# Own-token units in one piece of eight blocks, and 15 raw weight buffers in layer 1

## The chip, the cores and the metric

The kernel runs on all 8 cores of one Trainium2 chip. Each core computes 128 of the 1024 tokens and loads every weight it needs itself; no data passes between cores. The metric is the device time in microseconds of the slowest core, lower is better. The times shown are medians of several executions; the profile is of one more execution.

## What is computed

Two layers over a sequence of 1024 tokens of width 1024, in float32:

```python
def reference(x, ...):
    for layer in range(DEPTH):                      # DEPTH = 2
        i = layer // 2
        h = rms_norm(x, norm_mix[layer])
        if layer % 2 == 0:
            y = conv_rwkv_mixer(h, w_in_ab[i], ..., w_out_ab[i])   # gated conv | RWKV-7 state update
        else:
            y = swa_sink_mixer(h, w_qkv[i], ..., w_o[i])           # windowed attention with sinks
        x = x + y
        x = x + squared_relu_mlp(rms_norm(x, norm_mlp[layer]), mlp_up[layer], mlp_down[layer])
    return x

def squared_relu_mlp(h, w_up, w_down):
    return jnp.square(jax.nn.relu(h @ w_up)) @ w_down
```

The RWKV-7 mixer carries a state over the tokens, so each core runs it over a window of 8 chunks of 128 tokens that ends with its own tokens.

## The kernel before

All engines run straight-line programs written out by hand and tied together by semaphores; nothing is reordered by a scheduler. The weights are cut into 189 units of 128 x 1024 numbers (512 KB). A unit is loaded by SyncE (`load_unit`, L337) into a raw buffer `w_raw`, split by ScalarE into a rounded high part `w_hi` (`split_hi`, L382) and by VectorE into the remainder `w_lo` (`split_lo`, L387), and multiplied by TensorE (PE), which needs three products of the parts. Units 18 to 34, the own-token units, are not split: they are loaded into `w_own` and multiplied in plain float32 (L599).

The units in order are: 0 to 17 the RWKV inputs of the whole window (two halves of 9), 18 to 34 the inputs that only the core's own tokens need, 35 to 42 the output projection of layer 0, 43 to 74 and 75 to 106 its MLP up and down (`FIRST["up0"]` is 43), 107 to 116 the attention inputs (`FIRST["qkv"]` is 107), 117 to 124 the attention's output projection (`FIRST["wo"]`), 125 to 156 and 157 to 188 the MLP of layer 1.

**The chunk bodies.** From 115 to 460 us the program runs `body_pe`, `body_act`, `body_dve` and `body_pool` for n = 0 to 8. A body inverts a 128 x 128 triangular system for one chunk, level by level: PE makes small products, ScalarE or VectorE takes them out of PSUM, PE goes on with the result. In `body_pe` there are 13 places, `dense_pe(t, n, 0)` to `dense_pe(t, n, 12)`, called points here, where blocks of a dense unit are put between two steps of that chain. `dense_plan` says which blocks stand at which point. Units 10 to 17 fill every point of bodies 0, 1 and 2 with one or two blocks. The own-token units follow from body 3: four blocks at one point, four at the next, then one point without dense work, and so on to body 6, point 10. A unit's product is taken out of PSUM by VectorE at the point where it is complete (`dense_dve`, `own_dve`) and worked on by GpSimd (`dense_pool`, `own_pool`). Body 7 has no dense work. What follows some of the points is, in body 3:

- point 0: the state's products (L941) and level 0 (L874)
- point 1: the low-rank products (L760) and the state sums (L966)
- point 2: level 0's second product (L874), the row products (L897)
- point 3: level 1 (L874), more row products
- points 5 to 8: levels 1 to 3 with transposes between (L874, L913)
- point 10: the products of the 64-row blocks (L1066), point 11: L1082, which waits for three VectorE copies (the last is L1312), point 12: L1098, which waits for a ScalarE copy (L1182)

**Layer 1 by tokens.** `wo_pe` and `token_mlp_pe` run units 117 to 188 through `token_unit` (L1896): six matrix products of 512 columns each, with the core's tokens held in the array and the weights streamed. Between them PE transposes the squared up results (L1923), which ScalarE (relu, L1961) and GpSimd (square, L2045) make.

**The loads.** SyncE issues loads in the order of the units, and each one waits on its turn: a load into a raw buffer waits until the unit that had this buffer before is split (`w_lo`). Units from 35 on rotate through six raw buffers (`RAW_SLOTS`), so unit u waits for the split of unit u - 6. ScalarE and VectorE split three units ahead of the one that PE is at (`ahead`), and there are four split buffers, so the split of unit u also waits until PE is done with unit u - 4. During the attention proper (scores, softmax, values, from 664 to 692 us) no unit is multiplied and none is split. The attention needs one small transfer of its own, which GpSimd issues: it copies the keys to the other 64 partitions (`k_both_halves`, L1751).

The raw buffers' places in SBUF are `RAW_AT` in KB; `hidden` is the MLP's intermediate of layer 0 (89 to 137 KB), of which layer 1 uses a part.

Of the kernel before, what the change touches and what calls it, by code (L numbers as in the profile page):

```python
# [10 lines left out]
F32 = mybir.dt.float32  # L11
# [6 lines left out]
KD = D // P  # L18
# [97 lines left out]

RAW_SLOTS = ((0, 1), (1,), (2, 3, 4, 5, 0, 1))
SPLIT_SLOTS = ((0, 1), (0, 1), (2, 3, 0, 1))  # L120


def phase(u):
    return 0 if u < IN_BODIES else 1 if u < PHASE1 else 2


def unit_slots():

    raw_last, split_last, uses, plan = {}, {}, {}, []
    for u in range(N_UNITS):  # L130
        if FIRST["own"] <= u < PHASE1:
            plan.append(None)
            continue
        p = phase(u)
        n = u - (0, IN_BODIES, PHASE1)[p]
        raw, split = RAW_SLOTS[p][n % len(RAW_SLOTS[p])], SPLIT_SLOTS[p][n % len(SPLIT_SLOTS[p])]
        plan.append((raw, split, raw_last.get(raw), split_last.get(split), uses.get(raw, 0)))
        raw_last[raw], split_last[split] = u, u
        uses[raw] = uses.get(raw, 0) + 1
    return plan  # L140
# [9 lines left out]

def dense_plan():

    work, done, rest = {}, {}, False
    u, k = IN_BODIES, 0
    for n in range(LATE + 1):
        for point in range(len(STEPS_PRE)):
            if u == PHASE1:
                return work, done
            if rest:
                rest = False  # L160
                continue
            last = min(KD, k + (STEPS_PRE[point] if u < FIRST["own"] else 4))
            work[n, point] = (u, k, last)
            k = last
            if k == KD:
                done[n, point] = u
                rest = FIRST["own"] <= u
                u, k = u + 1, 0
    assert u == PHASE1
    return work, done  # L170


def hybrid_trunk(nc, xw, weights, vectors, lora, consts, out):
    base = 16512

    def at(name, shape, kb, dt=F32):
        return nc.alloc_sbuf_tensor_at(name, [P] + shape, dt, offset=base + int(kb * 1024))
# [14 lines left out]
    YA = at("conv_out", [4, L], 30)  # L192
    KV = at("k_v", [8, S], 89)

    RAW_AT = (33, 37, 57, 61, 65, 69)
    SPLIT_AT = ((41, 49), (45, 53), (73, 81), (77, 85))
    WR = [at(f"w_raw{j}", [1024], kb) for j, kb in enumerate(RAW_AT)]
    WH = [at(f"w_hi{j}", [1024], kb, F32R) for j, (kb, _) in enumerate(SPLIT_AT)]
# [41 lines left out]


    HD = at("hidden", [FF, 2, L], 89, F32R)
    H2 = at("h", [KD, 2, L], 137, F32R)
    M2 = at("mixed", [KD, 2, L], 149, F32R)
    SQX = at("squares", [KD, L], 161)
# [29 lines left out]
    with ExitStack() as ctx:  # L275
# [50 lines left out]
        def weight_index(u):  # L326
            return u if u < N_PRE else u - N_PRE

        def load_unit(sp, u):
            raw, _, before, _, _ = plan[u]  # L330
            if before is not None:
                sp.wait_ge(w_lo, splits_upto(before))
            if PHASE1 <= u < PHASE1 + 4:
                sp.wait_ge(unit_done, FIRST["own"])
            elif PHASE1 <= u < PHASE1 + len(RAW_SLOTS[2]):
                sp.wait_ge(unit_done, PHASE1)
            sp.dma_start(WR[raw][:, :], weights[weight_index(u)]).then_inc(raw_in[raw], 16)  # L337

        def load_own(sp, n):
# [35 lines left out]
        def split_hi(act, u):  # L375
            raw, slot, _, before, use = plan[u]
            act.wait_ge(raw_in[raw], 16 * use + 16)
            if before is not None:
                act.wait_ge(unit_done, before + 1)
            elif phase(u) == 2:  # L380
                act.wait_ge(unit_done, PHASE1)
            nc.scalar.copy(WH[slot][:, :], WR[raw][:, :]).then_inc(w_hi, 1)  # L382

# [308 lines left out]
        def bank(n):  # L692
            return PS[:, n, :].rearrange("p (a m) -> p a m", m=P)
# [1232 lines left out]
        def token_mlp_pe(t):  # L1926
            u0 = FIRST["up1"]
            for i, (n, p) in enumerate(UP_ORDER):
                if p == 0 and n >= 2:
                    t.wait_ge(u_relu, n - 1)  # L1930
                t.wait_ge(h1_lo, 4 if p < 2 else 8)
                token_unit(t, u0 + i, lambda j, part: H2[:, 2 * p + j, part, 0:OWN], B_UP[n % 2], p == 0, p == 3)
                if i == 1:
                    x2_transposes_pe(t, 1)
                if i - 3 in UP_LAST:
                    up_transposes_pe(t, UP_LAST.index(i - 3))
            for i, (half, p) in enumerate(DN_ORDER):
                if p % 4 == 0:
                    t.wait_ge(u_lo, 2 * (p // 4) + 2)
                token_unit(t, u0 + FF + i, lambda j, part: HD[:, 2 * p + j, part, 0:OWN], B_WO[half], p == 0, p == 15)  # L1940
                if i == 2:
                    up_transposes_pe(t, 7)

# [18 lines left out]

        def up_hi_act(act, n):
            act.wait_ge(u_tr, n + 1)
            nc.scalar.copy(HD[:, 4 * n:4 * n + 4, 0, 0:OWN], bank(B_HT[n % 2])).then_inc(u_hi, 1)

        def token_act(act, sp):
            for i in range(KD + 2 * FF):
# [31 lines left out]

        def up_lo_dve(dve, n):
            dve.wait_ge(u_hi, n + 1)
            nc.vector.tensor_tensor(HD[:, 4 * n:4 * n + 4, 1, 0:OWN], bank(B_HT[n % 2]),
                                    HD[:, 4 * n:4 * n + 4, 0, 0:OWN].bitcast(F32), ALU.subtract).then_inc(u_lo, 1)

        def result_dve(dve, half, parts):
            w = HALF // parts
# [282 lines left out]
```

## Time and profile before

| | |
|---|---|
| median of 3 executions | 815.27 us (808.71 to 818.41) |
| the profiled execution's own time | 813.04 us |
| its span, slowest core (core 7) | 811.2 us |
| spans of the 8 cores | 799.0 to 811.2 us |
| PE, VectorE, ScalarE, GpSimd busy | 87%, 66%, 50%, 22% of the span |
| moved by DMA | 108.4 MB, mean 134 GB/s |

The profiled execution is timed as a whole (813.04 us); the span is what lies between the first and the last instruction of its slowest core, and all rows are of that core unless they name another. PE is the busiest engine, but a share over the whole span is an average over stages that are bound by different things, so the stages are read one by one. "PEclk" is the share of TensorE's full clock that was granted: 1.0 is 2.4 GHz, 0.5 is 1.2 GHz, and a number between is a mean over time at either.

### The profile page before, as it was taken

How to read it: one execution, taken by the hardware profiler on the slowest of the kernel's cores; microseconds unless marked ns; L12 is line 12 of the kernel's file. 1: busy time of each engine (PE TensorE's matmuls, PEld its weight loads, DVE VectorE, ACT ScalarE, POOL GpSimd, SP SyncE). 2: the span in 40 equal slices, each digit the busy share in tenths (PEclk: the TensorE clock that was granted, in tenths of full speed). 3: DMA queues.
4: the chain of work that ended last, by engine and by line, in shares of the span. 5: the costliest groups of instructions: out<-in, count | busy, mean ns of one | idle time of the engine just before them, and what ended most of it. 6: DMA issues, size and time to landing. Idle time of an engine off the chain costs nothing.

```text
span 811.2 us, 23911 instructions; the slowest of 8 cores (799.0 to 811.2 us)
## 1 busy us (share of the span) xinstructions
PE 708.1 (87%) x9470; PEld 610.3 (75%) x9470; DVE 532.6 (66%) x822; ACT 405.2 (50%) x743; POOL 175.8 (22%) x194
## 2 busy tenths in 40 slices
PE   2796839999999999988978889999999985898997
PEld 1575727777788888776767789999999873676765
DVE  3893475666666456655642478888666784788876
ACT  5523324344434333443304257777555566687764
POOL 3430002251332303222400014222000432012100
PEclk9997959999999789999986789999999995999999
DMA  8530120102122112310210336877777560599996
GB/s 245 159 101 31 52 67 26 32 30 68 42 104 73 52 42 81 93 70 3 60 36 2 105 105 208 242 234 226 239 232 236 178 213 1 167 301 325 318 334 215
DMA packets 32493, 108.40 MB, mean 134 GB/s; under 512 B 3424, under 2 KB 5728, under 8 KB 32384
## 3 DMA queue, kind: packets, MB, share of 16 engines
q1 hardware_dynamic: 32176, 105.99, 41.7%
q8 instruction: 77, 1.26, 0.6%
q0 software_dynamic: 208, 0.88, 0.4%
q14 instruction: 32, 0.26, 0.1%
HBM read 106.24 MB, written 0.52 MB: 132 GB/s over the span
## 4 chain that ended last, share of the span: by engine, by line
PE 65%; DVE 12%; DMA 9%; issue 7%; ACT 4%; SPq 2%; POOL 1%; DVEq 0%; ACTq 0%; POOLq 0%
PE ps L414 13%; DMA w_raw<-weights 9%; PE ps L596 6%; PE ps L599 6%; PE ps L416 6%; PE ps L874 5%; PE ps L452 3%; DVE w_lo L387 3%; PE ps L1896 3%; PE ps L941 2%; PE ps L918 2%; ACT w_hi L382 2%; PE ps L913 1%; PE ps L760 1%; PE ps L1098 1%
## 5 line engine op out<-in xcount | busy, mean ns | idle before, releaser
L387 DVE TENSOR_TENSOR w_lo<-w_raw,w_hi 128x1024 fp32r<-128x1024 f32 x172 | 214.1, 1251 | 81.8 <-ACT w_hi L382 80.6
L382 ACT CAST w_hi<-w_raw 128x1024 fp32r<-128x1024 f32 x172 | 180.0, 1050 | 103.0 <-PE ps L452 36.7
L414 PE MATMUL ps<-h,w_hi 128*128 128x384 f32 (+1 forms) x296 | 83.7, 360 | 0.0
L416 PE MATMUL ps<-h,w_lo 128*128 128x192 f32 (+1 forms) x296 | 72.9, 246 | 0.0
L414 PE MATMUL ps<-hidden,w_hi 128*128 128x384 f32 x256 | 72.9, 359 | 0.0
L452 PE MATMUL ps<-h_first_half,w_hi 128*128 128x512 f32 x144 | 50.5, 435 | 20.4 <-DVE h_first_half L484 17.3
L416 PE MATMUL ps<-hidden,w_lo 128*128 128x192 f32 x256 | 64.1, 250 | 0.0
L416 PEld LDWEIGHTS ps<-h,w_lo 128*128 128x128 f32 x296 | 57.6, 195 | 0.0
L414 PEld LDWEIGHTS ps<-h,w_hi 128*128 128x128 f32 x296 | 56.6, 191 | 0.1
L599 PE MATMUL ps<-own_x,w_own 128*128 128x196 f32 x272 | 55.4, 348 | 0.2
L452 PEld LDWEIGHTS ps<-h_first_half,w_hi 128*128 128x128 f32 x144 | 29.1, 210 | 30.5 <-issue 25.0
L416 PEld LDWEIGHTS ps<-hidden,w_lo 128*128 128x128 f32 x256 | 48.9, 191 | 0.0
L414 PEld LDWEIGHTS ps<-hidden,w_hi 128*128 128x128 f32 x256 | 48.0, 188 | 0.0
L599 PEld LDWEIGHTS ps<-own_x,w_own 128*128 128x128 f32 x272 | 46.2, 197 | 2.4 <-issue 1.6
L596 PE MATMUL ps<-h_second_half,w_hi 128*128 128x512 f32 x128 | 44.9, 433 | 0.6 <-DVE stage_in_bodies L549 0.5
L1896 PE MATMUL ps<-w_hi,hidden 128*128 128x512 f32 x128 | 42.3, 399 | 2.1 <-DVE w_lo L387 2.1
L1896 PE MATMUL ps<-w_hi,h 128*128 128x512 f32 x128 | 42.4, 398 | 1.7 <-DVE h L1996 1.5
L1111 ACT COPY diag_y<-ps 128x256 f32<-128x256 f32 x32 | 11.9, 372 | 58.8 <-PE ps L874 58.7
L1349 POOL TENSOR_TENSOR diag_x<-diag_mt,constants 128x768 f32<-128x768 f32 x8 | 14.5, 1811 | 116.9 <-DVE diag_inv_t L1226 116.9
L1207 DVE TENSOR_TENSOR diag_inv<-diag_inv,ps 128x256 f32<-128x256 f32 x32 | 13.4, 420 | 38.0 <-PE ps L874 37.8
L461 ACT COPY hi_lo_part<-ps 128x192 f32<-128x192 f32 (+1 forms) x58 | 18.1, 312 | 33.9 <-PE ps L416 29.5
L1116 ACT COPY token_major<-ps 128x512 f32<-128x512 f32 x24 | 14.0, 585 | 40.2 <-PE ps L913 40.2
(321 smaller groups left out, 1575.8 us busy)
## 6 DMA issues: line engine op xcount, KB each, us to landing
w_raw<-weights SPq DMA_DIRECT2D x172, 512.0 KB, 5.0
w_own<-weights SPq DMA_DIRECT2D x17, 512.0 KB, 3.8
x_first_half<-xw SPq DMA_DIRECT2D x4, 512.0 KB, 11.6
x_second_half<-xw SPq DMA_DIRECT2D x2, 1024.0 KB, 18.1
own_x<-xw SPq DMA_DIRECT2D x2, 392.0 KB, 6.0
constants<-consts POOLq DMA_DIRECT2D x1, 768.0 KB, 9.6
residual<-xw SPq DMA_DIRECT2D x1, 768.0 KB, 6.1
lora_w<-lora SPq DMA_DIRECT2D x1, 512.0 KB, 19.7
```

The lines of the kernel that those rows point to most:

```text
L382: nc.scalar.copy(WH[slot][:, :], WR[raw][:, :]).then_inc(w_hi, 1)
L387: nc.vector.tensor_tensor(WL[slot][:, :], WR[raw][:, :], WH[slot][:, :].bitcast(F32), ALU.subtract).then_inc(w_lo, 1)
L414: nc.tensor.matmul(pair, WH[slot][:, w], both(k), start=first and k == 0, stop=False, skip_group_check=True)
L416: m = nc.tensor.matmul(acc_hi(a, n), WL[slot][:, w], both(k)[:, 0], start=False, stop=last and k == KD - 1, skip_group_check=True)
L452: m = nc.tensor.matmul(PS[:, acc_bank(a), :], ww[slot][:, w], H[half][:, k, part], start=k == 0 and ww is WH and part == 0, stop=k == KD - ...
L461: nc.scalar.copy(dst, acc_lo(a, n)).then_inc(lo_part, 1)
L596: m = nc.tensor.matmul(PS[:, 7, :], ww[slot][:, w], H[1][:, k, part], start=k == 0 and ww is WH and part == 0, stop=k == KD - 1 and ww is WL)
L599: m = nc.tensor.matmul(PS[:, 7, 0:LX], WO[(u - FIRST["own"]) % len(WO)][:, w], OX[k // 4][:, k % 4], start=k == 0, stop=k == KD - 1)
L874: m = MM(block_bank(bank_n, 32)[quarter(q), h], left[quarter(q), h], right[quarter(q), h], start=True, stop=True)
L918: m = MM(PS[:, B_Z, RH * h:RH * h + RH], nt(h), TOK[:, 2, RH * h:RH * h + RH], start=False, stop=True, skip_group_check=True)
L941: m = MM(PS[:, B_M[1], RH * h:RH * h + RH], TIT[:, h], ZZ[:, RH * h:RH * h + RH], start=True, stop=True)
L1896: m = nc.tensor.matmul(PS[:, bank_n, :], operand(j, part), w[slot][:, cols], start=first and j == 0 and part == 0 and w is WH, stop=last a ...
```

## The change

Two edits, and what they need.

The own-token units: all eight blocks of a unit stand at one point, and two points without dense work follow. The unit still takes three points, so the next one starts where it did; it is complete one point earlier, and VectorE's and GpSimd's work on it moves one point earlier too.

The raw buffers: from unit 117 on the loads rotate through 15 buffers, nine new ones first and then the old six. The new ones lie where earlier stages had their data. Six of them are free once the output projection of layer 0 is through, three once its MLP is, and two waits of SyncE say so. The split buffers are as before. The part of `hidden` that layer 1 uses is laid out by token without gaps (`hidden_by_token`, 89 to 121 KB), so that the three buffers at 125 to 137 KB don't overlap it.

```diff
-RAW_SLOTS = ((0, 1), (1,), (2, 3, 4, 5, 0, 1))
+RAW_SLOTS = ((0, 1), (1,), (2, 3, 4, 5, 0, 1), (6, 7, 8, 9, 10, 11, 12, 13, 14) + tuple(range(6)))
 def phase(u):
-    return 0 if u < IN_BODIES else 1 if u < PHASE1 else 2
+    return 0 if u < IN_BODIES else 1 if u < PHASE1 else 2 if u < FIRST["wo"] else 3
...
 def dense_plan():
-    work, done, rest = {}, {}, False
+    work, done, rest = {}, {}, 0
...
             if rest:
-                rest = False
+                rest -= 1
                 continue
-            last = min(KD, k + (STEPS_PRE[point] if u < FIRST["own"] else 4))
+            last = min(KD, k + (STEPS_PRE[point] if u < FIRST["own"] else KD))
             work[n, point] = (u, k, last)
             k = last
             if k == KD:
                 done[n, point] = u
-                rest = FIRST["own"] <= u
+                rest = 2 if FIRST["own"] <= u else 0
...
-    RAW_AT = (33, 37, 57, 61, 65, 69)
+    RAW_AT = (33, 37, 57, 61, 65, 69, 6.75, 11, 21, 25, 29, 202, 125, 129, 133)
...
     HD = at("hidden", [FF, 2, L], 89, F32R)
+    HDT = at("hidden_by_token", [FF, 2, OWN], 89, F32R)
...
             elif PHASE1 <= u < PHASE1 + len(RAW_SLOTS[2]):
                 sp.wait_ge(unit_done, PHASE1)
+            if u == FIRST["wo"]:
+                sp.wait_ge(unit_done, FIRST["up0"])
+            elif u == FIRST["wo"] + 6:
+                sp.wait_ge(unit_done, FIRST["qkv"])
             sp.dma_start(WR[raw][:, :], weights[weight_index(u)]).then_inc(raw_in[raw], 16)
...
-                token_unit(t, u0 + FF + i, lambda j, part: HD[:, 2 * p + j, part, 0:OWN], B_WO[half], p == 0, p == 15)
+                token_unit(t, u0 + FF + i, lambda j, part: HDT[:, 2 * p + j, part], B_WO[half], p == 0, p == 15)
```

On PE, at the start of body 3 (the `own_x` rows are the blocks of unit 18 at points 0 and 1, then of unit 19 at points 3 and 4; `own_x` is the core's own tokens in two tiles of four blocks), the order before is:

```order
L599 MATMUL ps<-own_x_84,w_own_86 128x196 x4
L941 MATMUL ps<-z_part,tri_inv_t 128x64 x8
L874 MATMUL ps<-diag_inv,diag_x 32x32 x32
L599 MATMUL ps<-own_x_85,w_own_86 128x196 x4
L760 MATMUL ps<-decay_aaa_in,lora_w 128x128 x8
L966 MATMUL ps<-token_major 64x64 x8
L966 MATMUL ps<-u_part,token_major 64x64 x8
L874 MATMUL ps<-diag_y,diag_inv_t 32x32 x32
L897 MATMUL ps<-a_r_b_k_dec 128x128 x8
L599 MATMUL ps<-own_x_84,w_own_87 128x196 x4
L874 MATMUL ps<-diag_inv,diag_x 32x32 x32
```

The same place of the changed kernel, whose lines stand seven further down and whose buffers have other numbers:

```order
L606 MATMUL ps<-own_x_93,w_own_95 128x196 x4
L606 MATMUL ps<-own_x_94,w_own_95 128x196 x4
L948 MATMUL ps<-z_part,tri_inv_t 128x64 x8
L881 MATMUL ps<-diag_inv,diag_x 32x32 x32
L767 MATMUL ps<-decay_aaa_in,lora_w 128x128 x8
L973 MATMUL ps<-token_major 64x64 x8
L973 MATMUL ps<-u_part,token_major 64x64 x8
L881 MATMUL ps<-diag_y,diag_inv_t 32x32 x32
L904 MATMUL ps<-a_r_b_k_dec 128x128 x8
L606 MATMUL ps<-own_x_93,w_own_96 128x196 x4
L606 MATMUL ps<-own_x_94,w_own_96 128x196 x4
```

The second four blocks moved up past two steps of the chain, and the steps behind points 1 and 2 now follow each other without dense work.

On SyncE, the loads of units 116 to 123 before (the first number in a name is the raw buffer):

```order
L337 DMA w_raw5_62<-weights 128x1024
L337 DMA w_raw0_57<-weights 128x1024
L337 DMA w_raw1_58<-weights 128x1024
L337 DMA w_raw2_59<-weights 128x1024
L337 DMA w_raw3_60<-weights 128x1024
L337 DMA w_raw4_61<-weights 128x1024
L337 DMA w_raw5_62<-weights 128x1024
L337 DMA w_raw0_57<-weights 128x1024
```

And the loads of units 116 to 127 in the changed kernel:

```order
L344 DMA w_raw5_62<-weights 128x1024
L344 DMA w_raw6_63<-weights 128x1024
L344 DMA w_raw7_64<-weights 128x1024
L344 DMA w_raw8_65<-weights 128x1024
L344 DMA w_raw9_66<-weights 128x1024
L344 DMA w_raw10_67<-weights 128x1024
L344 DMA w_raw11_68<-weights 128x1024
L344 DMA w_raw12_69<-weights 128x1024
L344 DMA w_raw13_70<-weights 128x1024
L344 DMA w_raw14_71<-weights 128x1024
L344 DMA w_raw0_57<-weights 128x1024
L344 DMA w_raw1_58<-weights 128x1024
```

The order of the units is the same; a buffer comes round after 15 loads where it came round after six.

## Rows read from the trace of the kernel before

**Rows 1.** Spans and mean granted clock of two cores, the fastest and the slowest.
```profile
core 2: 799.0 us, clock 0.944
core 7: 811.2 us, clock 0.931
```
**Rows 2.** Stretches: length, busy PE, PEld, DVE, ACT, POOL, clock, DMA share, GB/s.
```profile
665.00:692.00 27.00, 14.65 (x88) 8.47 (x84) 13.72 (x41) 15.02 (x48) 5.86 (x4) 0.68 0.05 20
729.00:808.00 79.00, 73.87 (x322) 56.22 (x320) 64.80 (x57) 54.02 (x58) 7.65 (x5) 1.00 0.93 306
```
**Rows 3.** The chain that ended last, from 725 us on, by line.
```profile
by line: DMA w_raw<-weights 50.2%; DVE w_lo L387 14.0%; issue 11.8%; PE ps L1896 10.2%; ACT w_hi L382 7.5%; DVE hidden L2003 2.2%; DVE result L2011 0.6%; DVEq L275 0.5%; ACT hidden L1965 0.3%; DVEq L386 0.1%; ACTq L379 0.1%; SPq L332 0.1%; 
```
**Rows 4.** Waits from 692 us to the end: total us, times, longest.
```profile
ACT w_hi L382 <- DMA w_raw<-weights: 20.5, 35, 1.5
...
PE ps L1923 <- POOL up_squares L2045: 2.7, 3, 1.6
PE ps L1896 <- DVE w_lo L387: 2.1, 6, 0.5
```
**Rows 5.** ScalarE's splits by line, 729.7 to 803.7 us: count, busy us, mean ns, idle.
```profile
L382 ACT CAST w_hi<-w_raw 128x1024 fp32r<-128x1024 f32 x47 | 49.4, 1053 | 22.4 <-DMA w_raw<-weights 20.5 <-PE ps L1896 1.8
```
**Rows 6.** Timeline of ScalarE: start, us, what; the first and last of those 47.
```profile
729.80 1.05 ACT L382 CAST w_hi<-w_raw 128x1024 fp32r<-128x1024 f32 x1 [1.61 <-PE ps L1896]
...
803.59 1.05 ACT L382 CAST w_hi<-w_raw 128x1024 fp32r<-128x1024 f32 x1 [0.18 <-DMA w_raw<-weights]
```
**Rows 7.** Timeline of PE in the token units.
```profile
692.44 0.47 PE L1896 MATMUL ps<-w_hi,mixed 128*128 128x512 f32 x1 [1.84 <-DVE mixed L1865]
...
750.99 0.63 PE L1923 MATMUL ps<-constants,up_squares 128*128 128x128 f32 x4 [1.63 <-POOL up_squares L2045]
...
759.27 0.62 PE L1896 MATMUL ps<-w_hi,hidden 128*128 128x512 f32 x2
...
762.00 0.62 PE L1896 MATMUL ps<-w_hi,hidden 128*128 128x512 f32 x2
```
**Rows 8.** Line L1896: durations in ns, first and last start in us.
```profile
L1896 PE MATMUL ps<-w_hi,hidden x128: 387/389/478, 758.8 to 807.6; 128*128 128x512 f32 x128
```
**Rows 9.** The page's costliest groups: VectorE's splits.
```profile
L387 DVE TENSOR_TENSOR w_lo<-w_raw,w_hi 128x1024 fp32r<-128x1024 f32 x172 | 214.1, 1251 | 81.8 <-ACT w_hi L382 80.6
```
**Rows 10.** Timeline of PE: four own-token blocks, and what follows them.
```profile
237.22 1.57 PE L599 MATMUL ps<-own_x,w_own 128*128 128x196 f32 x8
238.63 1.89 PE L941 MATMUL ps<-z_part,tri_inv_t 128*128 128x64 f32 x16
```
**Rows 11.** Timeline of PE: waits behind points without dense work, bodies 3 to 6.
```profile
271.33 1.11 PE L1082 MATMUL ps<-half_y_and_inv,mt 64*64 64x64 f32 x16 [1.30 <-DVE tri_inv_t L1312]
...
305.28 0.74 PE L874 MATMUL ps<-diag_inv,diag_x 32*32 32x32 f32 x64 [0.27 <-DVE diag_inv L1207]
...
332.61 1.16 PE L897 MATMUL ps<-a_r_b_k_dec 64*128 64x128 f32 x16 [0.87 <-DVE mt L1196]
...
359.01 1.11 PE L1098 MATMUL ps<-tri_inv_t,half_y_and_inv 64*64 64x64 f32 x16 [0.53 <-ACT half_y_and_inv L1182]
...
369.79 1.14 PE L904 MATMUL ps<-a_r_b_k_dec 64*128 64x256 f32 x8 [0.46 <-DVE state_in L1216]
```
**Rows 12.** Timeline of PE: own-token blocks around the ends of bodies 3 and 4.
```profile
272.81 2.36 PE L599 MATMUL ps<-own_x,w_own 128*128 128x196 f32 x8
...
289.84 1.90 PE L599 MATMUL ps<-own_x,w_own 128*128 128x196 f32 x8
...
317.18 1.59 PE L599 MATMUL ps<-own_x,w_own 128*128 128x196 f32 x8
...
327.69 1.59 PE L599 MATMUL ps<-own_x,w_own 128*128 128x196 f32 x8
```
**Rows 13.** Timeline of GpSimd: the copies of the keys.
```profile
654.62 1.13 POOL L1751 DMA_DIRECT2D k_both_halves<-k_both_halves  x2 [2.46 <-DVE k_both_halves L1728]
```
**Rows 14.** Timeline of PE: the first scores.
```profile
663.96 2.87 PE L1771 MATMUL ps<-k_both_halves,q 64*128 64x192 f32 x32
```

More of the change, by code:

```diff
@@ L134, in unit_slots @@
         p = phase(u)
-        n = u - (0, IN_BODIES, PHASE1)[p]
-        raw, split = RAW_SLOTS[p][n % len(RAW_SLOTS[p])], SPLIT_SLOTS[p][n % len(SPLIT_SLOTS[p])]
+        n = u - (0, IN_BODIES, PHASE1, FIRST["wo"])[p]
+        raw = RAW_SLOTS[p][n % len(RAW_SLOTS[p])]
+        slots = SPLIT_SLOTS[min(p, 2)]
+        split = slots[(u - (0, IN_BODIES, PHASE1)[min(p, 2)]) % len(slots)]
         plan.append((raw, split, raw_last.get(raw), split_last.get(split), uses.get(raw, 0)))
@@ L379, in split_hi @@
                 act.wait_ge(unit_done, before + 1)
-            elif phase(u) == 2:
+            elif phase(u) >= 2:
                 act.wait_ge(unit_done, PHASE1)
@@ L1964, in up_hi_act @@
             act.wait_ge(u_tr, n + 1)
-            nc.scalar.copy(HD[:, 4 * n:4 * n + 4, 0, 0:OWN], bank(B_HT[n % 2])).then_inc(u_hi, 1)
+            nc.scalar.copy(HDT[:, 4 * n:4 * n + 4, 0], bank(B_HT[n % 2])).then_inc(u_hi, 1)
         def token_act(act, sp):
@@ L2002, in up_lo_dve @@
             dve.wait_ge(u_hi, n + 1)
-            nc.vector.tensor_tensor(HD[:, 4 * n:4 * n + 4, 1, 0:OWN], bank(B_HT[n % 2]),
-                                    HD[:, 4 * n:4 * n + 4, 0, 0:OWN].bitcast(F32), ALU.subtract).then_inc(u_lo, 1)
+            nc.vector.tensor_tensor(HDT[:, 4 * n:4 * n + 4, 1], bank(B_HT[n % 2]),
+                                    HDT[:, 4 * n:4 * n + 4, 0].bitcast(F32), ALU.subtract).then_inc(u_lo, 1)
         def result_dve(dve, half, parts):
```

## The prediction

> **What bounds the kernel now.** First the spans of the cores: the slowest, core 7, takes 811.2 us at a mean granted clock of 0.931, the fastest 799.0 us at 0.944 [rows 1]. All eight run the same program, so up to 12 us between them is no matter of the order of work. The sum below is made against the profiled execution's own 813.04 us; the median of the three runs shown is 815.27 us, 2.2 us above it, and I carry the sum over by its ratio.
>
> Next, the stretches. From 665 to 692 us, in the attention, the DMA engines are nearly still: share 0.05 of their time, 20 GB/s. From 729 to 808 us, in the token units of layer 1, they are at 0.93 and 306 GB/s, and PE is busy for 73.87 of 79 us at full clock [rows 2]. PE looks like the bound there, but its busy time hides short stalls. The chain of waits for this stretch says that half of it (50.2%) is weight transfers and only 10.2% the products of L1896 [rows 3]. The waits say where they bite: ScalarE's split waits 20.5 us, 35 times, for a raw buffer to arrive [rows 4]. From the 47 splits of the last 47 units, the first at 729.80 and the last at 803.59 us [rows 5, 6], the pace is 73.79 / 46 = 1.604 us per unit. PE needs less: two units of six products go from 759.27 to 762.00 us, 1.365 us each [rows 7]. So from unit 142 on the transfers set the pace, while the attention before it left them idle. ScalarE (1.053 us a split) and VectorE (1.251 us) could both follow PE's pace [rows 5, 9].
>
> In the chunk bodies nothing of this holds. The own-token units stand from 237 us, and PE waits there only briefly, behind points without dense work [rows 11]. Four blocks take 238.63 - 237.22 = 1.41 us [rows 10], a unit twice that.
>
> **The raw buffers.** Before, unit u's transfer waits for the split of unit u - 6. Splits run three units ahead of PE, so when the attention begins units up to 119 are split, and transfers up to 119 + 6 = 125 are out: 9 of the 72 token units. After, they wait for unit u - 15, so transfers up to 134 are out, 18 units. The nine more need 9 x 1.604 = 14.4 us, which the 27 us of rows 2 hold. SyncE's two new waits cost nothing: unit 117's turn comes only when unit 116's buffer is split free, which needs PE past unit 106, and both conditions are older or as old.
>
> From 692 us, 54 transfers are left, 54 x 1.604 = 86.6 us, so the last lands some us after 779 us. PE starts at 692.44 us [rows 7] and starts its last product at 807.6 us [rows 8]; without transfer stalls it is still past 795 us when it wants the last unit. The lead of 18 units, 18 x 1.604 = 28.9 us, shrinks by 1.604 - 1.365 = 0.24 us per unit, 12.9 us over 54 units: it never runs out. The transfers stop being the bound, and PE is.
>
> What PE gets back: in the stretch of the 46 intervals it needs 46 x 1.365 = 62.8 us for products and five groups of transposes at up to 0.63 us (one of them in [rows 7]), 3.2 us, together 66.0 us. It took 73.8 us, so at most 7.8 us come back. From below: the waits that rows name outright, 2.7 us for the squares, whose relu stands behind a late split on ScalarE, and 2.1 us for `w_lo` [rows 4], 4.8 us, to which the restart of the product pipeline after each wait comes. I take **-7.0 us**, near the upper end, because the difference of paces counts whole stalls and the waits only their idle part. This gain lies on every core, since all load the same bytes.
>
> The keys' copy on GpSimd's queue now meets a full weight queue. It is issued at 654.62 us and the scores start at 663.96 us [rows 13, 14], 9.3 us later; two transfers of 48 KB behind even three weight transfers (4.8 us) fit. Cost 0; if not, the scores start later by the excess. The new layout of `hidden` changes no instruction's count or size: 0.
>
> **The own-token units.** The work on PE is the same. What changes is cover. Before, of three points two had 1.41 us of dense work and one none; now one has 2.82 us and two have none. 17 points lose their cover, one per unit. Work ahead of a point covers the chain only up to the step that starts at it, so 2.82 us at one point don't help the two behind. What a bare point costs is read from the points that are bare already, in whichever body: behind point 3, 0.87 us for the masked products (lost cover in body 4); behind point 12, 0.53 us (body 4); behind point 2, 0.46 us (body 5); between two levels with a transpose alone between them, 0.27 us (points 7, 5 and 7 of bodies 3, 5 and 6: 0.81 us) [rows 11]. The other eleven (points 1, 4, 6, 9 and 10 mostly) have two groups of products between the step and the one that needs it, or the keys' norms, and I take 0 for them. Sum: 0.87 + 0.53 + 0.46 + 0.81 = **+2.7 us**. The bound above: all 17 at the mean of the five rows, (1.30 + 0.27 + 0.87 + 0.53 + 0.46) / 5 = 0.69 us, makes 11.7 us. The bound below is 0, if what a row shows was a late neighbour and not the chain; a gain is possible only through the clock. The moved VectorE step (product out of PSUM) stands ahead of steps that wait for PE work behind the piece anyway, so nothing queued behind it is held longer; 0. GpSimd's part follows it, with the next point to run in; 0.
>
> **The clock.** Core 7 ran from 272.81 to 289.84 us at half clock (four blocks took 2.36 us there), from point 12 of body 3 to point 2 of body 4: 17.03 us. The same steps one body later, with as many dense pieces, took 327.69 - 317.18 = 10.51 us [rows 12]. So a spell like this costs 6.5 us. It began right after PE's wait of 1.30 us behind a bare point 11 [rows 11]. After the change that wait stays and point 10 ahead of it is bare too, which speaks for a spell on more cores; but a full 2.82 us of dense work then stands at point 12, which speaks for a short one. The Trainium skill (Perfetto Trace Analysis, Matmul Optimizations) says that matmuls should "execute back-to-back in batches", since the engine's power follows its use. By that rule the pieces of eight hold the clock better than pieces of four, and the term would be negative. The rows show only that a spell followed a stretch with few dense products, and the change makes those stretches longer. I take **0**, between -6.5 us (the spell goes) and +6.5 us (the slowest core has one more).
>
> **The sum.** 813.04 - 7.0 + 2.7 + 0 = 808.7 us on the profiled execution's scale, 0.5% faster; on the median's scale 808.7 / 813.04 x 815.27 = **811 us**.
>
> **Rivals.**
> - The own-token stage gets no slower, or gains through the clock. For it: eleven of 17 bare points cost nothing even in my own count, and the long spell of core 7 (6.5 us) may go. Against: another core is then the slowest, so I let it give at most 4 us. 813.04 - 7.0 + (0 to -4) = 806 to 802, on the median's scale 808 to 804 us.
> - Slower: the half-clock spells multiply. Its place is the ends of bodies 3 to 5, where after the change three steps of the chain stand between two dense pieces, where two stood. For it: the spell of rows 12 began in such a place. Against: it was one spell in four bodies on the slowest core, and the dense piece behind it is now twice as long. It decides when the slowest core has two more spells of 6.5 us: 813.04 - 7.0 + 2.7 + 13 = 821.7, on the median's scale 824 us. One more gives 817.5 us and is no verdict.
> - The tail's gain does not come: with transfers out of the way ScalarE and VectorE, in order and with four split buffers, hold PE up instead. For it: VectorE was busy for 64.80 of 79 us [rows 2]. Against: it needs 1.251 us a unit where PE needs 1.365. Then 1 us of the 7 remains: 813.04 - 1 + 2.7 = 814.7, median's scale 817 us.
>
> **Chances and range.** Forecast 48%, the own stage for free 25%, the spells 12%, no gain in the tail 15%. The measurement can tell about 1% from no change, here 807.1 and 823.4 us. Below lie most of the first rival and a little of the forecast: 0.24. Above lies the second, not all of it, with the bound of 11.7 us for the bare points: 0.10. The rest, 0.66, is the same. For 8 in 10 the range leaves out the far end of the first rival and most of the second: 803 to 820 us. The forecast's own range is 807 to 815 us.
>
> **What would show it.** Tail: no wait of ScalarE for a transfer after 692 us, a pace of 1.4 us per unit between the splits of the second half, PE's wait for the squares gone; transfers at high rate between 641 and 670 us. If ScalarE still waits for transfers, my step on the lead is wrong; if PE waits for `w_lo` without them, the third rival holds. Own stage: waits of 0.3 to 0.9 us at L874, L897 and L1098 behind points that had none; if their sum is over 6 us, my zeros are wrong. Clock: the length at 0.5 between 237 and 401 us, core by core. The whole is wrong if the spans of the cores move apart by more than the 12 us of before.

## The result, and the profile after

The changed kernel takes 825.42 us (median of four executions, 823.27 to 831.83), the kernel before beside it 813.88 us: a ratio of 1.016 (95% interval 1.011 to 1.021). In a later series of twelve executions it took 820.23 us beside 814.80, a ratio of 1.006 (1.004 to 1.009); the difference between the two series is taken up below. In both it is slower. The ratios leave out the executions in which one die ran at a lower clock than the other; the medians keep them. The prediction was 811 us, in a range of 803 to 820.

Spans of the cores in the profiled execution (826.49 us), the fastest and the slowest:

```profile
core 0: 809.8 us, clock 0.928
core 3: 824.6 us, clock 0.913
```

In [rows 1] the spans lay between 799.0 and 811.2 us. All eight cores are longer now, and the mean clocks are lower. The spans lie 14.8 us apart, more than the 12 us that the prediction named as a sign against it.

**The end of the program, where the gain was expected.** Stretches of core 3, its attention and its token units (length, busy PE, PEld, DVE, ACT, POOL, clock, DMA share, GB/s):

```profile
686.00:713.00 27.00, 15.14 (x89) 8.70 (x85) 13.35 (x41) 14.61 (x48) 5.86 (x4) 0.68 0.30 121
750.00:822.00 72.00, 71.26 (x323) 57.81 (x322) 65.72 (x59) 54.50 (x58) 7.58 (x6) 1.00 0.80 268
```

In [rows 2] the attention moved 20 GB/s and PE was busy for 73.87 of 79 us in the token units. Now the attention moves 121 GB/s, PE does the same work in 72 us and is idle for 0.7 of them. The chain of waits from 746 us on, by line, which was half DMA in [rows 3]:

```profile
by line: PE ps L1903 91.9%; PE ps L1930 3.6%; DVE result L2018 0.6%; DVEq L278 0.5%; issue 0.3%; DVEq L2015 0.0%
```

The waits of the token units (total us, times, longest; lines stand seven further down than in [rows 4]):

```profile
ACT w_hi L389 <- PE ps L1903: 19.6, 50, 2.1
...
PE ps L1903 <- DVE mixed L1872: 1.8, 1, 1.8
PE ps L1903 <- DVE h L2003: 1.5, 2, 0.8
```

ScalarE no longer waits for transfers: its 20.5 us for `w_raw` became 19.6 us for PE, which is now the one that everybody follows. PE's waits for the squares and for `w_lo` are gone. The first and the last of the last 47 splits, as in [rows 6]:

```profile
749.86 1.06 ACT L389 CAST w_hi<-w_raw 128x1024 fp32r<-128x1024 f32 x1 [0.25 <-PE ps L1903]
...
816.05 1.06 ACT L389 CAST w_hi<-w_raw 128x1024 fp32r<-128x1024 f32 x1 [0.30 <-PE ps L1903]
```

66.19 us for 46 intervals, where it was 73.79. So the tail's gain came, and in the size forecast.

**The own-token stage, where it was lost.** PE's waits of core 3 in this stage, before and after:

```profile
PE ps L874 <- issue: 5.1, 3, 2.3
PE ps L904 <- DVE nt_rk L1199: 2.4, 1, 2.4
PE ps L1082 <- DVE tri_inv_t L1312: 1.3, 1, 1.3
PE ps L897 <- DVE mt L1196: 0.9, 1, 0.9
...
PE ps L874 <- DVE diag_inv L1207: 0.5, 2, 0.3
```

```profile
PE ps L881 <- issue: 7.6, 5, 2.9
PE ps L911 <- DVE nt_rk L1206: 2.4, 1, 2.4
PE ps L1105 <- ACT half_y_and_inv L1189: 1.8, 2, 1.3
PE ps L904 <- DVE mt L1203: 1.7, 2, 0.9
PE ps L881 <- DVE diag_inv L1214: 1.7, 6, 0.3
PE ps L1089 <- DVE tri_inv_t L1319: 1.5, 2, 1.3
```

The stretch 233 to 415 us of core 3 before and after (length, busy PE, clock, DMA share, GB/s):

```profile
233.00:415.00 182.00, 164.45 (x3974) 0.96 0.21 68
```

```profile
233.00:415.00 182.00, 161.80 (x3495) 0.87 0.17 58
```

In the same 182 us PE got 12% fewer products done, although its busy time fell by only 1.6%: a product took longer on average. A mean clock of 0.96 is 2 x 0.04 x 182 = 15 us at 1.2 GHz, one of 0.87 is 47 us. A piece of that stage in the order of PE, core 3 of the changed kernel:

```profile
254.32 0.75 PE L881 MATMUL ps<-diag_y,diag_inv_t 32*32 32x32 f32 x64
255.00 0.66 PE L920 MATMUL ps<-constants,a_r_b_k_dec 128*128 128x128 f32 x4
255.93 0.45 PE L881 MATMUL ps<-diag_inv,diag_x 32*32 32x32 f32 x32 [0.28 <-DVE diag_inv L1214]
258.11 0.65 PE L881 MATMUL ps<-diag_inv,diag_x 32*32 32x32 f32 x32 [1.72 <-issue]
258.69 1.98 PE L756 MATMUL ps<-constants,key_norms 128*64 128x128 f32 x16
...
262.47 3.87 PE L606 MATMUL ps<-own_x,w_own 128*128 128x196 f32 x16
...
269.35 0.54 PE L881 MATMUL ps<-diag_y,diag_inv_t 32*32 32x32 f32 x41
272.13 0.54 PE L881 MATMUL ps<-diag_y,diag_inv_t 32*32 32x32 f32 x23 [2.23 <-issue]
272.60 1.97 PE L925 MATMUL ps<-token_major,nt 128*128 128x64 f32 x8
```

And the clock in the stretches around it (same columns as above):

```profile
254.30:257.70 3.40, 1.81 (x102) 1.00 0.27 104
257.90:264.50 6.60, 6.39 (x63) 0.50 0.01 2
264.70:271.30 6.60, 4.78 (x187) 1.00 0.25 82
271.50:278.10 6.60, 5.97 (x43) 0.50 0.01 2
```

Two points without dense work let PE run through groups of short products. Here a group of 64 breaks in the middle (after 32, after 41) for 1.72 and 2.23 us, and the profile names no other engine that it waited for; the last section tells what the records show of these breaks. In or behind such a gap the clock falls to 1.2 GHz, and it is back while PE is in the next piece of eight blocks (at 264.6 and 278.2 us).

Counted over all eight cores, between the first and the last own-token product the clock fell 18 times before and 55 times after. In 52 of the 55 the fall came in a gap in which PE was idle for 0.5 us or more, or at most 3.1 us behind it; of the stage's time at full clock only 28% lies so close to a gap. Of these 52 falls 25 stood behind a break without a releaser and 27 behind a wait that the profile names. But a gap alone does not decide: 14 of 62 such gaps had a fall before, 52 of 97 after. What else it takes was not separated.

### The profile page after: what moved, and what is told of

It is laid out like the page before. It is cut to its first block, busy times and chain, and to the rows that moved or that the text cites. A ratio compares the mean times of both kernels' runs of the same rounds, so it can differ in the third digit from the quotient of the medians.

```text
span 824.6 us, 23904 instructions; the slowest of 8 cores (809.8 to 824.6 us)
## 1 busy us (share of the span) xinstructions
PE 719.2 (87%) x9470; PEld 626.0 (76%) x9470; DVE 530.8 (64%) x822; ACT 405.4 (49%) x743; POOL 176.5 (21%) x194
## 4 chain that ended last, share of the span: by engine, by line
PE 76%; DVE 9%; issue 6%; ACT 3%; DMA 3%; SPq 2%; POOL 1%; DVEq 0%; ACTq 0%; POOLq 0%
PE ps L421 13%; PE ps L1903 11%; PE ps L606 7%; PE ps L423 6%; PE ps L603 6%; PE ps L881 5%; PE ps L459 3%; DMA w_raw<-weights 3%; PE ps L948 2%; PE ps L925 2%; PE ps L920 1%; PE ps L767 1%; PE ps L1038 1%; PE ps L748 1%; PE ps L437 1%
## 5 line engine op out<-in xcount | busy, mean ns | idle before, releaser
L606 PE MATMUL ps<-own_x,w_own 128*128 128x196 f32 x272 | 58.9, 379 | 0.2
L606 PEld LDWEIGHTS ps<-own_x,w_own 128*128 128x128 f32 x272 | 54.8, 225 | 1.2 <-issue 0.9
L1118 ACT COPY diag_y<-ps 128x256 f32<-128x256 f32 x32 | 11.9, 372 | 65.3 <-PE ps L881 65.1
L1356 POOL TENSOR_TENSOR diag_x<-diag_mt,constants 128x768 f32<-128x768 f32 x8 | 14.5, 1812 | 122.5 <-DVE diag_inv_t L1233 122.5
L1903 PE MATMUL ps<-w_hi,hidden_by_token 128*128 128x512 f32 x128 | 39.9, 390 | 0.0
L1123 ACT COPY token_major<-ps 128x512 f32<-128x512 f32 x24 | 14.1, 586 | 48.4 <-PE ps L920 48.4
L881 PEld LDWEIGHTS ps<-diag_y,diag_inv_t 32*32 32x32 f32 x2048 | 21.3, 105 | 17.3 <-issue 16.6
## 6 DMA issues: line engine op xcount, KB each, us to landing
x_second_half<-xw SPq DMA_DIRECT2D x2, 1024.0 KB, 18.5
```

What stands on the lines that cost most here:

```text
L606: m = nc.tensor.matmul(PS[:, 7, 0:LX], WO[(u - FIRST["own"]) % len(WO)][:, w], OX[k // 4][:, k % 4], start=k == 0, stop=k == KD - 1)
L881: m = MM(block_bank(bank_n, 32)[quarter(q), h], left[quarter(q), h], right[quarter(q), h], start=True, stop=True)
L1356: lev_pool.done(TT(XLC[:, 1:MASKED], MTC[:, :].unsqueeze(1).to_broadcast([P, MASKED - 1, 8, 32]), CON[:, C_MX + 32:C_MX + 32 * MASKED].rea ...
L1903: m = nc.tensor.matmul(PS[:, bank_n, :], operand(j, part), w[slot][:, cols], start=first and j == 0 and part == 0 and w is WH, stop=last a ...
```

## The experiments

The table has means over the eight cores of the profiled execution, worked out from the records behind the rows. "Stage" is from the first to the last own-token product. Since the last one does not stand at the same point in every kernel, the accounting goes by a longer stretch with fixed ends: from the first own-token product to the first product of layer 0's output projection. The column "worked out" is 220.3 us plus the change of PE's idle time plus 0.383 us for each us more at half clock, which is the price from [rows 12], (17.03 - 10.51) / 17.03.

| kernel | ratio to before | stage | of it half clock | long stretch | idle in it | half clock in it | worked out | up + down of layer 1 |
|---|---|---|---|---|---|---|---|---|
| before | 1 | 158.6 | 14.5 | 220.3 | 23.9 | 43.9 | | 100.6 |
| changed | 1.016 | 175.0 | 39.3 | 238.8 | 31.4 | 69.5 | 237.6 | 93.5 |
| changed, second series | 1.006 | 173.3 | 36.3 | 235.3 | 30.7 | 62.3 | 234.1 | 93.5 |
| own8_raw6 | 1.015 | 172.9 | 35.0 | 235.7 | 30.7 | 62.7 | 234.2 | 100.7 |
| own8_raw6_b | 1.017 | 170.2 | 31.6 | 233.1 | 29.8 | 59.7 | 232.2 | 100.8 |
| own44_raw15 | 0.987 | 157.7 | 11.9 | 219.7 | 24.0 | 41.8 | 219.5 | 93.5 |
| own44_raw15_b | 0.991 | 157.9 | 13.7 | 218.9 | 23.4 | 41.0 | 218.6 | 93.5 |
| own620_raw15 | 0.994 | 163.1 | 21.3 | 225.3 | 24.9 | 51.6 | 224.2 | 93.5 |
| own8_fill2 | 1.002 | 166.8 | 15.4 | 230.1 | 22.6 | 41.8 | 218.2 + 11.9 | 93.5 |
| own332_raw15 | 0.994 | 163.0 | 23.5 | 221.6 | 20.8 | 51.2 | 220.0 | 93.5 |
| own_places | 0.979 | 150.6 | 10.7 | 209.6 | 15.9 | 39.3 | 210.5 | 93.5 |
| own_places_b | 0.978 | 149.0 | 6.4 | 207.8 | 16.7 | 34.1 | 209.3 | 93.5 |
| own44_raw9 | | 158.3 | 14.1 | 219.6 | 23.2 | 41.8 | 218.8 | 95.8 |

Idle time and clock together account for every kernel within 1.6 us, so nothing points at a third cause. The differences are negative where little time was spent at half clock and positive where much was, which says that the price is somewhat low: PE's busy time in the long stretch (its length less the idle time) is 196.4 us before and 207.4 us in the changed kernel, 11.0 us for 25.6 us more at half clock, or 0.43 for each. The 11.9 us in the row of own8_fill2 are an estimate, its 34 added products at 0.35 us each.

**The own-token part alone**, the kernel before with:

```diff
...
-            last = min(KD, k + (STEPS_PRE[point] if u < FIRST["own"] else 4))
+            last = min(KD, k + (STEPS_PRE[point] if u < FIRST["own"] else KD))
...
-                rest = FIRST["own"] <= u
+                rest = 2 if FIRST["own"] <= u else 0
```

> The own-token part of the change alone: pieces of eight blocks and two bare points, six raw buffers as before. Theory: the whole loss sits in the own-token stage, about half of it waits behind bare points and half TensorE's clock. Then the stage (first to last own-token product, mean over cores) is as long as in the changed kernel, about 175 us against 158.6 before, with about 39 us of it at half clock against 14.5, the token units of layer 1 take the 101 us of before, and the time is 18 to 20 us above the kernel before, about 833 us. Rival: the own-token part costs the 2.7 us that I summed, and the 15 buffers lengthen the earlier stages; then the stage is near 161 us and the time about 817 us.

829.37 us, ratio 1.015 (1.011 to 1.020). The stage takes 172.9 us with 35.0 at half clock, the token units their 100.7 us. Loss and clock are a little smaller than the theory gave (833 us, 39 us at half clock), but it holds: the loss is in this part, without any help of the buffers. ScalarE waits for transfers as in [rows 4]:

```profile
ACT w_hi L382 <- DMA w_raw<-weights: 20.2, 40, 1.5
```

**The raw buffers alone**, the changed kernel with the same lines put back:

```diff
...
-            last = min(KD, k + (STEPS_PRE[point] if u < FIRST["own"] else KD))
+            last = min(KD, k + (STEPS_PRE[point] if u < FIRST["own"] else 4))
...
-                rest = 2 if FIRST["own"] <= u else 0
+                rest = FIRST["own"] <= u
```

> The raw buffers alone: 15 of them in layer 1, own-token units in two pieces of four as before. Theory: the own-token stage stays at 158 to 160 us with about 15 us at half clock, the token units of layer 1 (up and down together, mean over cores) fall from 100.8 to 93.5 us, and the time is 7 us under the kernel before, about 807 us. Rival: the buffers are part of the loss; then the stage before them is longer than 160 us here too and the time is no better than before.

803.93 us, ratio 0.987 (0.983 to 0.991); in a second series 806.26 us and 0.991 (0.987 to 0.994), inside the 801 to 807 us expected of it. The stage is as before, the token units fall to 93.5 us, on every core to within 0.1 us of each other. This part is the gain, and nothing of the loss.

**Six, two, none.** An own-token unit has these numbers of blocks at its three points, in place of 8, 0, 0:

```diff
+OWN_PIECES = (6, 2, 0)
...
+                blocks = OWN_PIECES[turn % len(OWN_PIECES)]
```

> 15 raw buffers, and each own-token unit as six blocks at one point, two at the next, and one bare point: one bare point of three, as in the kernel before, but with uneven pieces. Theory (the stretches without dense products let the clock fall): with two blocks at the second point the time at half clock in the stage falls from 39 us to some 15 to 25 us, PE's idle time from 20 to about 14 us, the stage to 160 to 165 us, the time to 808 to 815 us. Rival (a large dense piece is what pulls the clock down): six blocks in one go still leave 30 us or more at half clock, and the stage at 168 us or more.

809.03 us, ratio 0.994 (0.991 to 0.997); half clock 21.3 us, stage 163.1 us. Two blocks at the second point take some 60 to 70% of the loss away (the long stretch is 225.3 us, between 235.3 and 238.8 with eight and 219.7 with four and four): 0.7 us of dense products per unit, moved by one point, are worth 10 to 13 us. The rival's 30 us at half clock did not come.

**More work at the bare point.** This kernel adds two products at the first bare point of each unit:

```diff
...
+                elif k >= KD:
+                    m = nc.tensor.matmul(PS[:, 7, 256:256 + LX], CON[:, C_ID:C_ID + P], OX[k - KD][:, 0], ...)
...
```

> The changed kernel with two more products of the same kind at the first of the two bare points of every unit; they multiply the identity into unused columns, nobody reads them, and the unit's product is taken one point later. Added work on PE: 17 x 2 x 0.35 us = 12 us. Theory (bare stretches let the clock fall): time at half clock falls from 39 to some 15 to 25 us, which gives back 0.38 us for each us, 5 to 9 us, and the added products cover some 3 us of waits; so the stage is about as long as in the changed kernel, 175 to 179 us, although 12 us of work were added. Rival (the dense pieces themselves pull the clock down): half clock stays at 39 us or grows, and the stage takes 184 us or more, the time 832 us or more.

816.22 us, ratio 1.002 (0.999 to 1.004): with some 12 us of useless work added, the kernel is 4 to 9 us faster than the changed one in that one's two series. Half clock in the stage falls from 39.3 to 15.4 us, as the theory had it, and idle time from 19.9 to 11.1 us, which is more than it asked for; the stage takes 166.8 us where 175 to 179 were expected. The added products (L610) on core 3:

```profile
259.55 0.75 PE L888 MATMUL ps<-diag_y,diag_inv_t 32*32 32x32 f32 x64
260.27 0.63 PE L927 MATMUL ps<-constants,k_v 128*128 128x128 f32 x4
260.74 0.83 PE L610 MATMUL ps<-own_x,constants 128*128 128x196 f32 x4
261.50 0.75 PE L888 MATMUL ps<-diag_inv,diag_x 32*32 32x32 f32 x64
262.18 0.66 PE L927 MATMUL ps<-constants,a_r_b_k_dec 128*128 128x128 f32 x4
262.98 1.03 PE L888 MATMUL ps<-diag_y,diag_inv_t 32*32 32x32 f32 x64
```

The last of these rows is the group that broke at 269.9 us in the changed kernel (behind the same transposes of `a_r_b_k_dec`); with the added products two groups ahead of it, it runs through, and the clock stays at full speed there. The rival, that the dense pieces pull the clock down, is out: more dense work brought it up. Since the added products both close gaps and fill the bare stretch, this run does not tell which of the two keeps the clock.

**Bare points chosen by their place.** Per body, with single bare points at 1, 4, 6 and 9 only:

```diff
...
+    pieces = [((3, 0, 8),)]
+    for n in range(3, LATE + 1):
+        pieces += [((n, 2, 4), (n, 3, 4)), ((n, 5, 8),), ((n, 7, 4), (n, 8, 4))]
+        pieces += [((n, 10, 2), (n, 11, 2), (n, 12, 2), (n + 1, 0, 2)) if n < LATE else ((n, 10, 4), (n, 11, 4))]
...
```

> 15 raw buffers; never two bare points in a row, and the bare ones are points 1, 4, 6 and 9 of each body, where my count put no cost. Per body: four and four blocks at points 2 and 3, eight at point 5, four and four at 7 and 8, two each at 10, 11, 12 and 0 of the next body; the first unit stands whole at point 0 of body 3. So five of 17 units are one piece of eight with a single bare point behind it. Theory (a long stretch without dense products costs the clock, not the size of a piece): half clock in the stage 15 us or less, PE's idle time about 11 us, the stage 155 to 158 us, the time at or up to 3 us under that of 15 buffers with pieces of four, 800 to 805 us. Rival (pieces of eight cost the clock): half clock over 20 us, the time over 808 us.

796.73 us, ratio 0.979 (0.975 to 0.982), the fastest kernel of this study, better than expected. PE's waits of core 3 in the stage, the slowest core:

```profile
PE ps L887 <- issue: 2.3, 3, 1.3
PE ps L1095 <- DVE tri_inv_t L1325: 0.9, 2, 0.4
PE ps L917 <- DVE mt_rb L1212: 0.8, 1, 0.8
PE ps L1079 <- issue: 0.7, 1, 0.7
```

4.9 us of idle time in the stage (mean over cores) where the kernel before has 12.6. The wait of 2.4 us for `nt_rk`, which both kernels above show, is gone as well. Core 5 went through 152 us of it at full clock:

```profile
233.00:385.00 152.00, 145.78 (x3670) 1.00 0.23 75
```

Five of the 17 units stand here in one piece of eight, each with one bare point behind it. So pieces of eight do not cost by themselves. What does, by these runs, is two bare points in a row (the changed kernel against own620_raw15) and bare points at places where the chain is short of cover (own44_raw15 against this kernel).

> The arrangement with bare points only at 1, 4, 6 and 9 once more, for its size: 0.975 to 0.983 of the kernel before, and 27 to 30 us under the changed kernel.

796.60 us, 0.978 (0.974 to 0.982), as expected. Under the changed kernel it is by 24 us in the same series, less than the 27 to 30 expected, and by 29 us against the first series.

**No bare point at all.**

```diff
+OWN_PIECES = (3, 3, 2)
...
```

> 15 raw buffers; three, three and two blocks at the three points of a unit, no bare point at all. What is new: the next unit's first product stands right behind the last and waits until VectorE has taken the product out of the PSUM bank. Theory: the clock stays up (half clock under 15 us), but 17 such waits of 0.5 to 1 us on PE add 8 to 15 us of idle time, the stage takes 163 to 170 us and the time is 808 to 815 us. Rival: the waits are hidden or short and no bare point is left, then the stage is under 157 us and the time under 803 us.

808.47 us, ratio 0.994 (0.992 to 0.997): time and stage as forecast, but not for the reasons given. The wait for VectorE came (4.0 us in all over three places, mean over cores, not 17 waits), and the clock did not stay up: 23.5 us at half clock. On core 0:

```profile
296.16 1.23 PE L612 MATMUL ps<-own_x,w_own 128*128 128x196 f32 x6 [1.98 <-DVE own_t L589]
```

```profile
298.00:327.00 29.00, 29.00 (x348) 0.50 0.12 38
```

One wait of 1.98 us, and then 29 us at 1.2 GHz in which PE is busy all the time. Three of the eight cores did so. The theory "bare stretches lower the clock" is too narrow: this kernel has no bare point, and each of its 15 falls came in a gap of 0.5 us or more or at most 1.6 us behind it. Why the clock stayed low so long here is open. A spell lasts 12.5 us on average (23.5 x 8 / 15) and 5.7 us in the changed kernel (39.3 x 8 / 55), but the size of the pieces does not order this: with pieces of four it is 5.0 to 6.4 us, with six and two 4.4, and in own_places, which has five pieces of eight, 10.7 us.

**Nine raw buffers**, one execution beside its profile, for the step on the lead; pieces of four:

```diff
-RAW_SLOTS = ((0, 1), (1,), (2, 3, 4, 5, 0, 1), (6, 7, 8, 9, 10, 11, 12, 13, 14) + tuple(range(6)))
+RAW_SLOTS = ((0, 1), (1,), (2, 3, 4, 5, 0, 1), (6, 7, 8) + tuple(range(6)))
...
```

> Pieces of four, nine raw buffers in layer 1 in place of 15. This tests the step on the lead of the transfers. When the attention begins units up to 119 are split, so transfers up to 128 are out. Unit u lands (u - 128) x 1.604 us after 692 us; PE wants it (u - 117) x 1.365 us after 692.4, less some 6.6 us for the splits three units ahead and their latency. By these two lines the transfers fall behind at about unit 143 with six buffers (seen: from 142 on), at about 163 with nine, and never with 15. So with nine the up and down stages together should take 97 us, between 100.6 (six) and 93.5 (15). Rival: nine buffers give the whole gain, 93.5 us (then it was the room that mattered and not the lead), or none, 100 us or more.

The execution took 814.78 us; one time is too little to compare, and the tail is what this kernel was run for. Up and down together took 95.8 us, between 93.5 and 100.6, with 94.3 to 97.3 us on seven of the cores; on core 1, which came to its token units last, 93.5. ScalarE of core 0 waits for a transfer eight times where it waited 34 times with six buffers and not once with 15 (7 to 19 times on the eight cores):

```profile
ACT w_hi L389 <- DMA w_raw<-weights: 4.3, 8, 1.2
```

So it is the lead; the sum by paces, which gave 97 us, is 1.2 us off.

**Do the parts add up?** By the first series they don't: 1.015 and 0.987 make 1.002, the whole was 1.016.

> The changed kernel once more, beside its own-token part alone on one chip. Taken apart, the parts came out at 1.015 (own-token part) and 0.987 to 0.991 (buffers), which multiply to 1.002 to 1.006, while the whole came out at 1.016. Theory (the parts add up, the clock's spells vary between executions and chips): beside each other the whole is 7 to 8 us below the own-token part alone, about 0.991 of it, with the same 62 to 70 us at half clock between the first own-token product and the output projection. Rival (the two parts disturb each other): the whole is no more than 3 us below the own-token part alone.

> The own-token part alone once more, beside the whole change. Theory: 1.02 to 1.025 of the kernel before, 7 to 8 us above the whole change. Rival (the parts disturb each other): 1.015, and within 3 us of the whole change.

Beside each other the whole took 820.23 us, the own-token part alone 830.68: 10 us less, where 7 to 8 were expected and the buffers alone gave 7 to 10. They add up. The own-token part came out at 1.017 (1.012 to 1.022), short of the 1.02 to 1.025 expected. What differs between the two series of the changed kernel is at least in part the clock: by the spans and granted clocks of the executions behind the ratios, as 2 x (1 - clock) x span, the mean core spent 128.5 us of its whole span at half clock in the first and 120.5 in the second, against 104 to 105 for the kernel before. At 0.38 for each, the 8 us make 3.1 of the 5 us by which the mean spans differ. The profiled executions had as many falls in the stage (55 and 56). Why the second series spent less time at half clock stays open.

## Why the prediction was wrong

Step by step, in the order of the sum:

- **The tail, -7.0 us: right.** Up and down together fell from 100.6 to 93.5 us, 7.1 us, on the mean core. The stretch of 46 intervals that was to need 66.0 us took 66.19. Transfers ran through the attention, PE became the bound, no split waited for a transfer. The third rival, that ScalarE and VectorE would hold PE up, did not come: ScalarE waits for PE.
- **The keys' copy, 0: right.** It was issued at 675.44 and the scores began at 685.09 us, 9.7 us later, where [rows 13, 14] had 9.3:

```profile
675.44 1.13 POOL L1758 DMA_DIRECT2D k_both_halves<-k_both_halves  x2 [1.75 <-DVE k_both_halves L1735]
...
685.09 2.22 PE L1778 MATMUL ps<-k_both_halves,q 64*128 64x192 f32 x24 [0.17 <-issue]
```

- **The bare points, +2.7 us: right mechanism, too small.** PE's idle time in the stage grew by 7.3 us (12.6 to 19.9, mean over cores). Half of it is what the sum counted: the waits with a named releaser went from 7.3 to 11.1 us, 3.7 us, at the places named (L897 by 1.1, L874 by 1.1, L1098 by 1.3). The other half, 3.5 us, has no releaser: breaks in groups of short products ("issue", 4.7 to 8.2 us). These rows stood in the trace of before too, and I read only the waits that ended on another engine; the sum had no term for them. The bound of 11.7 us held, though it was made of named waits alone.
- **The clock, "I take 0, between -6.5 and +6.5": this step failed.** The long stretch spent 69.5 us at half clock where it spent 43.9, and 25.6 x 0.383 = 9.8 us is the largest item of the loss. The price per us came from [rows 12] and was near what the busy times give (0.38 against 0.43; the clock's records put that spell at 273.42 to 290.49 us, so 0.6 of its 17.03 us ran at full clock). What was wrong was the number of spells. I counted from one spell on one core, and asked whether that core would have one or two more. The change makes the same gaps on all cores at the same program places, and the falls went from 18 to 55. The rows that could have told were there: [rows 11] shows a wait of 1.30 us and [rows 12] the clock falling behind it (2.1 us after its end), and the change makes more such waits. The term should have been taken on every core, as so many new gaps times a chance. With the rate of before, 18 falls to 62 gaps, the 97 gaps would still have given only 28 falls; the share of gaps with a fall rose too, and that no row of before showed.

The sum as measured, on the mean core: 7.5 us of idle time and 9.8 of clock make 17.3 of the 18.5 us that the long stretch grew by. These 18.5 less 7.1 in the tail are 11.4 us; with the median before, 813.9 + 11.4 = 825.3 us, and 825.42 was measured. So close a fit is in part luck, as the sum is of mean cores and the time of the slowest: by the second series it is 814.8 + 15.0 - 7.1 = 822.7 us, and 820.23 was measured. The second rival, "the half-clock spells multiply", named this mechanism and gave 824 us; I put 12% on it. That its figure came so near is luck too: it kept 2.7 us for the waits, where 7.5 us of idle time came, and 13 us for two spells of one core. Its place was too narrow (the ends of bodies 3 to 5; the spells of core 3 start at 248, 258, 271 us and so on through the stage).

The rule of the Trainium skill that the prediction weighed (Perfetto Trace Analysis, Matmul Optimizations) says that matmuls should "execute back-to-back in batches". By it the pieces of eight were to hold the clock better than pieces of four. The traces of this case agree as to "back-to-back": 52 of 55 falls came in or close behind a gap. They speak against larger batches with wider gaps between them: with the same 136 blocks the stage was at half clock for 31.6 to 39.3 us as one batch per three points (four profiles), for 11.9 to 14.5 us as four and four, and for 6.4 to 10.7 us at the chosen points.

## What to carry to other kernels

Dense work between the steps of a dependent chain did two things here: it covered the chain's latency, and it kept TensorE from going idle, and with that its clock up; gathering it into larger pieces took both away at the places left bare. Put it first where the rows show PE waiting or breaking off, also where the break has no releaser; leave bare those points where other products stand between a step and its user, and not two in a row, which cost most here. When a change makes more idle gaps on TensorE, count the clock's falls over all cores and price them, since 7 us of idle time here brought along 10 us of slower clock.

## What the runs showed of the hardware that was not expected

- Adding some 12 us of products that nobody reads made the changed kernel faster, by 4 to 9 us.
- At 1.2 GHz PE can be busy for all of 29 us without the clock coming back, as the last rows of the kernel with three, three and two blocks show.
- PE breaks off in the middle of a group of short products that wait for no other engine: groups of 64 products of 32 x 32 split as 32 + 32 or 41 + 23 with 1.7 to 2.9 us between (up to 3.9 us on other cores), at the same program places on all cores. The records tell what is missing there: PE's own instructions. Counted along PE's recorded products and weight loads, all 41 gaps over 0.5 us without a releaser in the stage of the changed kernel, and all 342 in the 13 traces, stand multiples of 256 records from one another, to within one record, and each ends 1.0 to 1.7 us after the end of a packet of the DMA queue that the profile calls "instruction". That queue moved 77 packets of 16 KB, one for each 256 of PE's 19763 records (the line below: packets, MB, share of the span of core 3 of the changed kernel). PE went through the 256 records ahead of such a gap in 3.2 us (median, changed kernel) and through others in 6.1 us: where short products follow each other without longer ones, PE is more often done with its instructions before the next have come. That is read from the records; no run changed the supply, and what paces it is open. In the products of the levels (L874) these breaks took 3.6 us of the stage before, 7.3 us in the changed kernel and 2.6 us with the added products (means over cores).

```profile
q8 instruction: 77, 1.26, 0.6%
```
